# Gated linear attention in a hybrid layer: scaled queries ahead of the masks, both output parts summed by TensorE, gates ahead of the evictions

## The chip, the cores and the metric

The kernel runs on one core of one Trainium2 chip. The metric is the device time of one execution in microseconds (us). The core has five engines that run their own instruction streams and meet through semaphores: TensorE (PE, matmuls; PEld is its weight load), VectorE (DVE), ScalarE (ACT), GpSimd (POOL) and SyncE (SP, which issues DMAs).

## The reference, cut to what matters

Two layers (DEPTH = 2) of a mixer run over 1280 tokens: 1024 latent tokens and 256 prompt tokens, ten tiles of 128. Each layer has one input projection, three groups of heads (attention A, differential attention B, gated linear attention C) and one output projection. The change is in group C and in the end of the projection, where C's queries, keys and gates are made:

```python
g_f = split_heads(log_sigmoid(c_lr[..., :16] @ c_w_f + c_b_f) / 16.0, C_HEADS)   # g_b likewise from the other 16 columns

def step(s, inp):                       # one chunk of 64 tokens; one scan per direction
    qc, kc, vc, gc = inp
    cum = jnp.cumsum(gc, axis=-2)
    q_t = qc * jnp.exp(cum)
    k_t = kc * jnp.exp(-cum)
    a = jnp.where(mask, jnp.einsum('bhid,bhjd->bhij', q_t, k_t), 0.0)
    o = jnp.einsum('bhid,bhde->bhie', q_t, s) + jnp.einsum('bhij,bhje->bhie', a, vc)
    last = cum[..., -1:, :]
    s_new = jnp.exp(last)[..., 0, :, None] * s + jnp.einsum('bhjd,bhje->bhde', kc * jnp.exp(last - cum), vc)
    return s_new, o
...
return o_f + flip(o_b), s_f, s_b        # both directions summed
```

## The kernel before

Each layer is a row of blocks, and the engines meet at the end of every block: modulation, projection, GLA (`gla_block`), attention, output. There is no scheduler; each engine's instructions stand in the order in which the code writes them, and an engine runs them strictly in that order.

**End of the projection.** The projection is a list of products (`uses`), each 24 matmuls on TensorE, evicted from one of four PSUM banks by ScalarE. The last six (numbers 64 to 69, block "cT") make C's queries and keys, transposed: three pieces of 512, 512 and 256 tokens for queries, then the same for keys. Product i waits until product i-4 is evicted. Among them stand the gates: `gate_products` on TensorE (line 431: five groups, each of two token tiles; the first four groups before product 64, the fifth before product 66), `gate_softplus` on ScalarE (lines 510 to 518: Abs, Exp, Ln over all groups of a call, with a table load where the function changes), and a last combination on VectorE (line 666), which also frees the PSUM bank that the fifth group reuses. On ScalarE the softplus of the first four groups stands behind the eviction of product 64, that of the fifth behind the eviction of product 66.

**GLA, forward loop.** For every token tile t (both directions d in one pass), by engine, in the order of each engine's code:

- TensorE: turn the keys (line 762), scores (line 771), running sums of the gates of tile t+2 (line 748), state products (line 781), outputs within the chunk (line 792). The outputs wait for tile t's masks; what stands behind them, the turning of tile t+1, waits with them.
- ScalarE: copy the turned keys (line 854), the exponentials of tile t+1 (`exps`, lines 835 to 844), then wait for the outputs and copy them to SBUF (`oi`, line 858).
- VectorE: the masks of tile t (line 900, two instructions, from PSUM), the scaled queries and keys of tile t+1 (`scale_qk`: line 882, then lines 884 and 885), the state masks of tile t (line 909, four, from PSUM), two steps of the forward state (`advance`, line 890).
- GpSimd: the block-diagonal queries of tile t+1 (line 814, two), as soon as line 882 is done. The scores of tile t+1 wait for them.

**GLA, backward loop.** Tile by tile from the last one, VectorE makes two steps of the backward state (line 890) and TensorE multiplies both directions' states by the scaled queries (line 802, four matmuls, eight rows in the trace, two PSUM banks in turn). VectorE adds `oi` (`join`, line 921) two tiles later, and that frees the PSUM bank. ScalarE, meanwhile free, copies the keys and queries of the attention (`split_hi`, lines 1028 to 1034), and GpSimd computes what is left of them (`split_lo`, lines 1045 and 1046).

Of the kernel before, what the change touches and what calls it, by code (L numbers as in the profile page):

```python
# [41 lines left out]
T = TS + TP  # L42
# [242 lines left out]
def projection_block(nc, l, io, per, oc, f, s):  # L285

    with ExitStack() as ctx:
# [39 lines left out]
        LR_AT = U_USE0 + 3  # L327
        GATES_AT = first_use[len(BLOCKS) - 1], first_use[len(BLOCKS) - 1] + 2
        pre = [tp[i // 2][:, (i % 2) * 4:(i % 2) * 4 + 4, :].rearrange("p k c -> p (k c)") for i in range(4)]
# [128 lines left out]
        def _(act):  # L458
# [69 lines left out]
            for i, (b, what, j) in enumerate(uses):  # L528
                if i == last_use[b] and b + 1 < len(BLOCKS):
                    for k in range(4, KD):  # L530
                        hi_w((b + 1) * KD + k)
                evacuate(i)
                if i == LR_AT:
                    act.wait_ge(s["p_lr"], 1)
                    for n in range(2):
                        first, end = n * KD, min((n + 1) * KD, T)
                        act.copy(per["lrT"][0:2 * RANK, first * P:end * P].rearrange("r (t p) -> r t p", p=P),
                                 tp[n][0:2 * RANK, 0:end - first, :]).then_inc(s["p_lrT"], 1)
                elif i == GATES_AT[0]:
                    gate_softplus(FIRST_GATES)  # L540
                elif i == GATES_AT[1]:
                    gate_softplus(LAST_GATES)
                if 0 < i <= Z_BLOCKS * T:
                    head_std(i - 1)
                if b == 0 and j + 2 < T:
                    hi_h(j + 2)
                    if j + 3 < T:
                        f.square(act, j + 3)
                if i == first_use[b] and b + 1 < len(BLOCKS):
                    for k in range(4):  # L550
                        hi_w((b + 1) * KD + k)
# [123 lines left out]
def gla_block(nc, l, io, per, mid, att, s):  # L675
# [6 lines left out]
    with ExitStack() as ctx:  # L682
# [24 lines left out]
        oc = mid["oc"]  # L707

        def slot0(t):
            return 0 if t < TS else NC_S + 1  # L710
# [31 lines left out]
        def _(pe):  # L742
# [51 lines left out]
            for n, t in enumerate(backward):  # L794
# [3 lines left out]
                if n >= 2:  # L798
                    pe.wait_ge(s["g_oc"], n - 1)
                for c in range(2):  # L800
                    for d in range(2):
                        mm = pe.matmul(cum_ps[n % 2][c * CHUNK:(c + 1) * CHUNK, 0:CV], qt[:, t, d, c * CHUNK:(c + 1) * CHUNK],
                                       st[:, d, slot0(t) + step_of(d, t, c), :], start=(d == 0), stop=(d == 1))
                mm.then_inc(s["g_inter"], 1)
# [20 lines left out]
        def _(act):  # L825
# [23 lines left out]
            for t in range(T):  # L849
# [8 lines left out]
                act.copy(oi[:, t, :], o_ps[:, 0:CV]).then_inc(s["g_oi"], 1)  # L858
            for u in ("A", "B"):
                split_hi(act, s, att, u, 0)  # L860

        @block.vector
        def _(dve):
# [30 lines left out]
            for t in range(T):  # L894
                b = t % 2
                for d in range(2):
                    dve.wait_ge(s["g_at"], 2 * t + d + 1)
                    if t >= 2:
# [3 lines left out]
                                      ALU.mult).then_inc(s["g_am"], 1)  # L902
                if t + 1 < T:
                    scale_qk(t + 1)
                dve.wait_ge(s["g_ds"], t + 1)
# [11 lines left out]

            def join(n):
                t = backward[n]
                dve.wait_ge(s["g_inter"], n + 1)  # L920
                dve.tensor_tensor(oc[:, t, :], cum_ps[n % 2][:, 0:CV], oi[:, t, :], ALU.add).then_inc(s["g_oc"], 1)

            dve.wait_ge(s["g_oi"], T)
            for n, t in enumerate(backward):
# [3 lines left out]
                if n == TP - 1:  # L928
                    dve.sem_inc(s["g_chain"], 1)
                if n >= 2:  # L930
                    join(n - 2)
            join(T - 2)
            join(T - 1)


# [997 lines left out]
```

## Time and profile before

| | us |
|---|---|
| median of 3 runs (lowest, highest) | 2284.24 (2280.51, 2285.55) |
| the profiled execution's own time | 2285.16 |
| its span in the trace | 2283.3 |
| PE, DVE, ACT, POOL busy | 2060.1, 1392.5, 867.7, 941.1 |

The span is the time from the first to the last recorded instruction; 1.9 us of the execution's own time lie around it. The program's loop runs every block twice, once per layer. In the trace the first layer's last six products stand at 400 to 438 us, its GLA at 439 to 515 us; the second layer's at 1542 to 1577 us and at 1578 to 1654 us.

### The profile page before, as it was taken

The numbers are of one execution on the slowest core, as the hardware profiler recorded it, in microseconds if no ns is written. First come the engines' busy times: TensorE is split into PE (matmuls) and PEld (weight loads), VectorE is DVE, ScalarE is ACT, GpSimd is POOL, SyncE is SP. The second block draws the span as 40 slices with busy tenths as digits, with TensorE's granted clock in tenths as the row PEclk, the third lists the DMA queues.
The fourth block names the chain that finished last, engine by engine and source line by source line (L and its number), as shares of the span: only waits on it lengthen the run. The fifth ranks groups of instructions, "written<-read, shape, count | busy, mean of one in ns | idle before, by whom it ended". The sixth has DMA issues, their size and how long they took to land. (4 is left out here: it accounts for less than half of the span.)

```text
span 2283.3 us, 29207 instructions
## 1 busy us (share of the span) xinstructions
PE 2060.1 (90%) x10801; PEld 1444.6 (63%) x10801; DVE 1392.5 (61%) x2320; ACT 867.7 (38%) x1804; POOL 941.1 (41%) x498
## 2 busy tenths in 40 slices
PE   3799999878999999979937999998799999999798
PEld 1678988655555555537715789886455555555386
DVE  1668300395788788876506683003967887888774
ACT  1432221433555555442114322214345555554421
POOL 0211111134888788840002111111348887887400
PEclk8999999898999999999959999998989999999899
DMA  7332222101111110024373322221011111110333
GB/s 279 106 120 77 75 81 68 35 2 43 20 20 27 27 20 20 14 82 139 102 273 106 120 77 75 81 68 35 2 43 20 20 27 27 20 20 14 109 117 106
DMA packets 188758, 154.99 MB, mean 68 GB/s; under 512 B 125180, under 2 KB 152256, under 8 KB 186560
## 3 DMA queue, kind: packets, MB, share of 16 engines
q1 hardware_dynamic: 185424, 152.56, 22.0%
q8 instruction: 88, 1.44, 0.3%
q10 hardware_dynamic: 3184, 0.47, 0.1%
q14 instruction: 62, 0.51, 0.1%
HBM read 114.58 MB, written 38.42 MB: 67 GB/s over the span
## 5 line engine op out<-in xcount | busy, mean ns | idle before, releaser
L1179 POOL TENSOR_TENSOR prob_sums<-prob_sums,probs 128x1024 f32<-128x1024 f32 x246 | 586.3, 2383 | 74.0 <-ACT probs L1344 45.9
L1344 ACT ACTIVATE probs<-scores 128x512 f32<-128x512 f32 x672 | 360.9, 604 | 375.3 <-PE scores L1239 159.5
L558 POOL TENSOR_TENSOR w_lo<-w_stage,w_hi 128x512 fp32r<-128x512 f32 (+2 forms) x112 | 131.1, 1202 | 782.8 <-ACT w_hi L468 782.8
L1395 DVE TENSOR_REDUCE neg_max_parts<-work 128x1 f32<-128x512 f32 (+1 forms) x640 | 395.9, 684 | 67.5 <-PE work L1217 62.1
L411 PE MATMUL z_acc<-w_hi,h_hi 128*128 128x512 f32 (+1 forms) x640 | 239.6, 374 | 13.2 <-DVE h_lo L577 8.9
L411 PE MATMUL z_acc<-w_lo,h_hi 128*128 128x512 f32 (+1 forms) x640 | 236.5, 370 | 0.0
L411 PE MATMUL z_acc<-w_hi,h_lo 128*128 128x512 f32 (+1 forms) x640 | 236.4, 369 | 0.0
L666 DVE SCALAR_TENSOR_TENSOR oc<-h_tr,oc 128x512 f32<-128x512 f32 x10 | 6.4, 692 | 333.6 <-ACT oc L516 333.6
L411 PE MATMUL z_acc<-h_hi,w_hi 128*128 128x512 f32 (+1 forms) x480 | 173.8, 362 | 0.0
L411 PE MATMUL z_acc<-h_hi,w_lo 128*128 128x512 f32 (+1 forms) x480 | 172.8, 360 | 0.0
L411 PE MATMUL z_acc<-h_lo,w_hi 128*128 128x512 f32 (+1 forms) x480 | 172.5, 359 | 0.0
L1427 DVE RECIPROCAL recip_sums<-work 128x512 f32<-128x512 f32 x32 | 107.5, 3358 | 79.9 <-PE work L1270 79.8
L1253 PE MATMUL att_out<-probs,vB 128*64 128x512 f32 x640 | 154.3, 602 | 0.6 <-DVE oa L1406 0.6
L1253 PE MATMUL att_out<-probs,vA 128*64 128x512 f32 x640 | 154.3, 603 | 0.0
L1176 POOL TENSOR_TENSOR prob_sums<-probs 128x1024 f32<-128x1024 f32 x32 | 76.4, 2387 | 173.8 <-ACT probs L1344 173.8
L1236 PE MATMUL scores<-qTA,kTA 128*128 128x512 f32 (+1 forms) x352 | 143.7, 410 | 2.1 <-ACT probs L1344 1.1
L411 PEld LDWEIGHTS z_acc<-w_hi,h_hi 128*128 128x128 f32 x640 | 121.9, 190 | 35.7 <-DVE h_lo L577 10.5
L1237 PE MATMUL scores<-qT2A,kTA 128*128 128x512 f32 (+1 forms) x352 | 136.1, 389 | 0.0
L411 PEld LDWEIGHTS z_acc<-w_hi,h_lo 128*128 128x128 f32 x640 | 121.7, 190 | 19.8
L411 PEld LDWEIGHTS z_acc<-w_lo,h_hi 128*128 128x128 f32 x640 | 122.0, 191 | 18.4
L1217 PE MATMUL work<-kTA,qTA 128*128 128x512 f32 (+1 forms) x416 | 126.7, 404 | 7.1 <-DVE qTA L1381 3.9
L1239 PE MATMUL scores<-qT2B,kTB 128*128 128x512 f32 (+1 forms) x352 | 120.8, 417 | 8.0 <-ACT probs L1344 8.0
(237 smaller groups left out, 3689.6 us busy)
## 6 DMA issues: line engine op xcount, KB each, us to landing
w_stage<-in_w_in SPq DMA_DIRECT2D x80, 256.0 KB, 3.1
mod_w<-in_w_mod SPq DMA_DIRECT2D x16, 1024.0 KB, 14.1
z_scratch<-z_out SPq DMA_DIRECT2D x60, 256.0 KB, 2.0
cv<-u_scratch SPq DMA_DIRECT2D x20, 512.0 KB, 6.4
mod_w<-in_w_mod SPq DMA_DIRECT2D x16, 512.0 KB, 20.9
u_scratch<-z_out SPq DMA_DIRECT2D x32, 256.0 KB, 2.0
out_y_sample<-y_tiles SPq DMA_DIRECT2D x16, 512.0 KB, 5.1
q_rawA<-z_scratch SPq DMA_DIRECT2D x16, 320.0 KB, 4.3
```

The costliest lines, as they stand in the source:

```text
L411: mm = pe.matmul(acc, w_ap if w_first else h_ap, h_ap if w_first else w_ap, start=(k == 0 and q == 0), stop=(k == KD - 1 and q == 2))
L558: pool.tensor_tensor(w_lo[:, n % RING, 0:cols], stage[:, n % STAGES, 0:cols], w_hi[:, n % RING, 0:cols].bitcast(F32), ALU.subtract).then_i ...
L1176: ins = pool.tensor_tensor(a, pr[:, (n - 1) % NPB, :], pr[:, n % NPB, :], ALU.add)
L1179: ins = pool.tensor_tensor(a, a, pr[:, n % NPB, :], ALU.add)
L1217: mm = pe.matmul(bank[:, x * SEQ:x * SEQ + n], qT[u][0:rows, tile_rows(t)], kT[u][0:rows, k0:k0 + n], start=True, stop=True)
L1236: pe.matmul(out, kT[u][:, keys], qT[u][:, q], start=True, stop=False)
L1237: mm = pe.matmul(out, kT2[:, keys], qT2[u][:, q], start=False, stop=True)
L1239: mm = pe.matmul(out, kT[u][:, keys], qT2[u][:, q], start=True, stop=True)
L1253: mm = pe.matmul(ob[rows, :], v[u][:, j, :], probs[:, q], start=(j == 0), stop=(j == KT_S - 1))
L1344: act.activation(pr[:, n % NPB, c * NB:(c + 1) * NB], sc[m % SCORE_BANKS][:, :], ACT.Exp, scale=SCALE[u]).then_inc(s["a_exp"], 1)
L1395: dve.tensor_reduce(dst, src, AX_X, ALU.max, negate=True).then_inc(s["a_wkdve"], 1)
L1427: dve.reciprocal(rs[:, :], wk[sums_use(p) % WORK_BANKS][:, :]).then_inc(s["a_wkdve"], 1)
```

## The change

Three things are edited. In the projection the gates move: on ScalarE each softplus call stands ahead of the eviction of its place instead of behind it, and the fifth group (TensorE's products and ScalarE's softplus) stands at product 68 instead of product 66. In GLA's forward loop `scale_qk(t + 1)` stands ahead of tile t's masks. In GLA's backward loop TensorE also multiplies `oi` by a slice of the identity and adds it in PSUM, so that the sum is done there; VectorE's `join` is gone, and ScalarE copies the sum to `oc`, with the two `split_hi` calls now standing among these copies.

```diff
--- before.py
+++ after.py
@@ -325,7 +325,7 @@
 
         V_BLOCK = [kind for kind, _, _ in BLOCKS].index("cv")
         LR_AT = U_USE0 + 3
-        GATES_AT = first_use[len(BLOCKS) - 1], first_use[len(BLOCKS) - 1] + 2
+        GATES_AT = first_use[len(BLOCKS) - 1], first_use[len(BLOCKS) - 1] + 4
         pre = [tp[i // 2][:, (i % 2) * 4:(i % 2) * 4 + 4, :].rearrange("p k c -> p (k c)") for i in range(4)]
         soft = [oc5[:, i, :] for i in range(T // 2)]
         FIRST_GATES, LAST_GATES = range(4), range(4, T // 2)
@@ -529,6 +529,10 @@
                 if i == last_use[b] and b + 1 < len(BLOCKS):
                     for k in range(4, KD):
                         hi_w((b + 1) * KD + k)
+                if i == GATES_AT[0]:
+                    gate_softplus(FIRST_GATES)
+                elif i == GATES_AT[1]:
+                    gate_softplus(LAST_GATES)
                 evacuate(i)
                 if i == LR_AT:
                     act.wait_ge(s["p_lr"], 1)
@@ -536,10 +540,6 @@
                         first, end = n * KD, min((n + 1) * KD, T)
                         act.copy(per["lrT"][0:2 * RANK, first * P:end * P].rearrange("r (t p) -> r t p", p=P),
                                  tp[n][0:2 * RANK, 0:end - first, :]).then_inc(s["p_lrT"], 1)
-                elif i == GATES_AT[0]:
-                    gate_softplus(FIRST_GATES)
-                elif i == GATES_AT[1]:
-                    gate_softplus(LAST_GATES)
                 if 0 < i <= Z_BLOCKS * T:
                     head_std(i - 1)
                 if b == 0 and j + 2 < T:
@@ -705,6 +705,8 @@
         ds_ps = [ps("ds0"), ps("ds1")]
         block = ctx.enter_context(nc.Block())
         oc = mid["oc"]
+
+        HI_AT = {0: "A", 4: "B"}
 
         def slot0(t):
             return 0 if t < TS else NC_S + 1
@@ -798,9 +800,11 @@
                 if n >= 2:
                     pe.wait_ge(s["g_oc"], n - 1)
                 for c in range(2):
+                    rows = slice(c * CHUNK, (c + 1) * CHUNK)
+                    pe.matmul(cum_ps[n % 2][rows, 0:CV], per["ident"][:, rows], oi[:, t, :], start=True, stop=False)
                     for d in range(2):
-                        mm = pe.matmul(cum_ps[n % 2][c * CHUNK:(c + 1) * CHUNK, 0:CV], qt[:, t, d, c * CHUNK:(c + 1) * CHUNK],
-                                       st[:, d, slot0(t) + step_of(d, t, c), :], start=(d == 0), stop=(d == 1))
+                        mm = pe.matmul(cum_ps[n % 2][rows, 0:CV], qt[:, t, d, rows], st[:, d, slot0(t) + step_of(d, t, c), :],
+                                       start=False, stop=(d == 1))
                 mm.then_inc(s["g_inter"], 1)
 
         @block.gpsimd
@@ -856,8 +860,12 @@
                     exps(t + 1)
                 act.wait_ge(s["g_o"], t + 1)
                 act.copy(oi[:, t, :], o_ps[:, 0:CV]).then_inc(s["g_oi"], 1)
-            for u in ("A", "B"):
-                split_hi(act, s, att, u, 0)
+
+            for n, t in enumerate(backward):
+                if n in HI_AT:
+                    split_hi(act, s, att, HI_AT[n], 0)
+                act.wait_ge(s["g_inter"], n + 1)
+                act.copy(oc[:, t, :], cum_ps[n % 2][:, 0:CV]).then_inc(s["g_oc"], 1)
 
         @block.vector
         def _(dve):
@@ -893,6 +901,8 @@
             scale_qk(0)
             for t in range(T):
                 b = t % 2
+                if t + 1 < T:
+                    scale_qk(t + 1)
                 for d in range(2):
                     dve.wait_ge(s["g_at"], 2 * t + d + 1)
                     if t >= 2:
@@ -900,8 +910,6 @@
                     dve.tensor_tensor(am[:, b, d, :, :], at_ps[d][:, 0:CV].rearrange("p (h i) -> p h i", h=C_HEADS),
                                       per["tri64"][:, d, :].unsqueeze(1).broadcast_to([P, C_HEADS, CHUNK]),
                                       ALU.mult).then_inc(s["g_am"], 1)
-                if t + 1 < T:
-                    scale_qk(t + 1)
                 dve.wait_ge(s["g_ds"], t + 1)
                 for c in range(2):
                     for d in range(2):
@@ -915,11 +923,6 @@
                 for c in range(2):
                     advance(0, t, c)
 
-            def join(n):
-                t = backward[n]
-                dve.wait_ge(s["g_inter"], n + 1)
-                dve.tensor_tensor(oc[:, t, :], cum_ps[n % 2][:, 0:CV], oi[:, t, :], ALU.add).then_inc(s["g_oc"], 1)
-
             dve.wait_ge(s["g_oi"], T)
             for n, t in enumerate(backward):
                 advance(1, t, 1)
@@ -927,10 +930,6 @@
                 dve.sem_inc(s["g_bwd"], 1)
                 if n == TP - 1:
                     dve.sem_inc(s["g_chain"], 1)
-                if n >= 2:
-                    join(n - 2)
-            join(T - 2)
-            join(T - 1)
 
 
 KT = (PAST + DEC_SEQ + SEQ) // P
```

What stands where, on the engines that are waited for. First VectorE in one turn of the forward loop; `a_masked` are the masks, `ob<-cqT` and the two `k_scaled` are `scale_qk`, `states<-ds` the state masks, `states<-states` the two steps of the state. Before:

```order
L890 SCALAR_TENSOR_TENSOR states<-states,exp_last 128x256 x2
L900 TENSOR_TENSOR a_masked<-at,tri_by_chunk 128x256 x2
L882 SCALAR_TENSOR_TENSOR ob<-cqT,exps 128x256
L884 TENSOR_TENSOR k_scaled<-ckT,exps 128x256
L885 TENSOR_TENSOR k_scaled<-ckT,exps 128x256
L909 TENSOR_TENSOR states<-ds,bdmask 128x256 x4
```

The same turn on VectorE now:

```order
L898 SCALAR_TENSOR_TENSOR states<-states,exp_last 128x256 x2
L890 SCALAR_TENSOR_TENSOR ob<-cqT,exps 128x256
L892 TENSOR_TENSOR k_scaled<-ckT,exps 128x256
L893 TENSOR_TENSOR k_scaled<-ckT,exps 128x256
L910 TENSOR_TENSOR a_masked<-at,tri_by_chunk 128x256 x2
L917 TENSOR_TENSOR states<-ds,bdmask 128x256 x4
```

The masks of tile t stand behind the three scalings of tile t+1, and so behind whatever those wait for; nothing else moved in the turn.

ScalarE at the end of GLA before, with the semaphores that each row waits for; `ob<-gla_o` is the copy of the outputs, the CASTs are `split_hi` of A and of B:

```order
L858 COPY ob<-gla_o 128x256 [waits g_o]
L1028 CAST k_stackA<-k_rawA 128x12x64 [waits a_rawA]
L1029 CAST q_stackA<-q_rawA 128x10x64
L1034 CAST q_stackA<-q_rawA 128x10x64
L1032 CAST k_stackB<-k_rawB 128x12x32 [waits a_rawB]
L1032 CAST k_stackB<-k_rawB 128x12x32
L1033 CAST q_stackB<-q_rawB 128x10x32
L1034 CAST q_stackB<-q_rawB 128x10x32
```

The same place on ScalarE now:

```order
L862 COPY ob<-gla_o 128x256 [waits g_o]
L1027 CAST k_stackA<-k_rawA 128x12x64 [waits a_rawA]
L1028 CAST q_stackA<-q_rawA 128x10x64
L1033 CAST q_stackA<-q_rawA 128x10x64
L868 COPY oc<-cum 128x256 [waits g_inter] x4
L1031 CAST k_stackB<-k_rawB 128x12x32 [waits a_rawB]
L1031 CAST k_stackB<-k_rawB 128x12x32
L1032 CAST q_stackB<-q_rawB 128x10x32
L1033 CAST q_stackB<-q_rawB 128x10x32
L868 COPY oc<-cum 128x256 [waits g_inter] x6
```

Ten copies of the sums have come in, four of them ahead of B's casts. They replace ten additions on VectorE.

## Rows read from the trace of the kernel before

**Rows 1.** Timeline of DVE: start us, us, what, count, [idle before, releaser]; one forward turn.

```profile
466.80 0.76 DVE L900 TENSOR_TENSOR a_masked<-at,tri_by_chunk 128x256 f32<-128x256 f32 x2
467.47 0.42 DVE L882 SCALAR_TENSOR_TENSOR ob<-cqT,exps 128x256 f32<-128x256 f32 x1
...
468.13 1.26 DVE L885 TENSOR_TENSOR k_scaled<-ckT,exps 128x256 f32<-128x256 f32 x1
469.32 1.40 DVE L909 TENSOR_TENSOR states<-ds,bdmask 128x256 f32<-128x256 f32 x4
...
471.80 0.76 DVE L900 TENSOR_TENSOR a_masked<-at,tri_by_chunk 128x256 f32<-128x256 f32 x2
```

**Rows 2.** Timeline of POOL in the same turn.

```profile
467.96 2.33 POOL L814 TENSOR_TENSOR q_blockdiag<-ob,bdmask 128x512 f32<-128x512 f32 x2 [2.67 <-DVE ob L882]
```

**Rows 3.** Timeline of PE, first layer's forward loop: tiles 0, 1 and 9.

```profile
448.60 1.15 PE L792 MATMUL gla_o<-cv,a_masked 64*64 64x64 f32 x32
...
450.04 1.08 PE L771 MATMUL at<-q_blockdiag,k_scaled 128*64 128x256 f32 x8
...
490.46 1.08 PE L771 MATMUL at<-q_blockdiag,k_scaled 128*64 128x256 f32 x8 [0.55 <-POOL q_blockdiag L814]
...
492.63 1.15 PE L792 MATMUL gla_o<-cv,a_masked 64*64 64x64 f32 x32
```

**Rows 4.** Timeline of ACT: the end of the exponentials of tile 1.

```profile
445.79 0.91 ACT L844 ACTIVATE exps<-cum,last_cum 128x64 f32<-128x64 f32 x4
```

**Rows 5.** Timeline of DVE: scaled queries of tile 2, masks and state masks of tile 9.

```profile
452.44 0.43 DVE L882 SCALAR_TENSOR_TENSOR ob<-cqT,exps 128x256 f32<-128x256 f32 x1 [0.33 <-ACT exps L844]
...
491.82 0.76 DVE L900 TENSOR_TENSOR a_masked<-at,tri_by_chunk 128x256 f32<-128x256 f32 x2
492.67 1.42 DVE L909 TENSOR_TENSOR states<-ds,bdmask 128x256 f32<-128x256 f32 x4
```

**Rows 6.** Timeline of PE: first layer, products 65 to 69 (last matmul of 65 and 69, first of 68 and 69).

```profile
413.90 0.39 PE L411 MATMUL z_acc<-h_lo,w_hi 128*128 128x512 f32 x1
417.85 2.04 PE L431 MATMUL h_tr<-gate_w,lrT 33*128 33x256 f32 x4 [3.56 <-DVE oc L666]
...
429.82 0.39 PE L411 MATMUL z_acc<-h_hi,w_hi 128*128 128x512 f32 x1
...
435.26 0.28 PE L411 MATMUL z_acc<-h_hi,w_hi 128*128 128x256 f32 x1
...
438.01 0.28 PE L411 MATMUL z_acc<-h_lo,w_hi 128*128 128x256 f32 x1
```

**Rows 7.** Timeline of ACT in the same stretch: both softplus calls and what follows.

```profile
409.37 2.07 ACT L510 ACTIVATE oc<-h_tr 128x512 f32<-128x512 f32 x4
...
418.73 0.56 ACT L494 COPY cqT<-z_acc 128x512 f32<-128x512 f32 x1
...
424.82 0.60 ACT L510 ACTIVATE oc<-h_tr 128x512 f32<-128x512 f32 x1
...
430.83 0.57 ACT L494 COPY ckT<-z_acc 128x512 f32<-128x512 f32 x1
```

**Rows 8.** Timeline of PE, backward loop: turns 2 and 9 of layer one, turn 1 of layer two.

```profile
500.20 1.98 PE L802 MATMUL cum<-states,ob 128*64 128x256 f32 x8 [2.74 <-DVEq L927]
...
511.94 1.09 PE L802 MATMUL cum<-states,ob 128*64 128x256 f32 x8 [0.39 <-DVE oc L921]
...
1635.86 1.98 PE L802 MATMUL cum<-states,ob 128*64 128x256 f32 x8 [2.60 <-DVEq L927]
```

**Rows 9.** The line 802 over the whole trace: duration ns min/median/max.

```profile
L802 PE MATMUL cum<-states,ob x160: 379/402/689, 496.4 to 1653.5; 128*64 128x256 f32 x160
```

**Rows 10.** Timeline of DVE: the last addition of the first layer's GLA.

```profile
514.55 0.42 DVE L921 TENSOR_TENSOR oc<-cum,ob 128x256 f32<-128x256 f32 x1 [0.94 <-PE cum L802]
```

**Rows 11.** Windows: stretch, its us, busy us (instructions) of PE, PEld, DVE, ACT, POOL, granted clock, DMA.

```profile
465.00:470.00 5.00, 4.31 (x54) 3.02 (x54) 4.89 (x13) 2.56 (x12) 2.33 (x3) 1.00 0.00 0
...
500.00:503.00 3.00, 2.04 (x10) 0.87 (x11) 2.57 (x5) 0.00 (x0) 1.95 (x2) 0.50 0.06 12
```

## The prediction, made before the changed kernel was run

> **What bounds the kernel now.** I read the page's engine shares first and then went straight to the stretches that the edits touch, since a mean over the span says nothing about them. Per layer these are the last six products, GLA's forward loop and GLA's backward loop; all three stand alone between two meetings of the engines, so what one of them gains or loses reaches the end of the program at full price.
>
> The forward loop turns every 5.00 us (masks at 466.80 and at 471.80), and VectorE has no gap in it: 0.67 us of masks, 1.85 of scaling, 2.48 of state masks and steps [rows 1]. One of its instructions is long for a reason that isn't its own: the third scaling takes 1.26 us where its twin before it takes 0.42, and GpSimd's block-diagonal pair starts 0.17 us ahead of it [rows 1, 2]. So the loop is bound by VectorE. TensorE is busy 4.31 us of 5.00 at the full 2.4 GHz [rows 11]; ScalarE has time left.
>
> In the last six products TensorE stands still for 3.56 us before the fifth gate group, until VectorE has read the first group [rows 6], because ScalarE began its softplus only at 409.37, behind the eviction of product 64 [rows 7]. After that the fifth group's four rows take 2.04 us and the next product starts at the lower clock.
>
> The backward loop's turn is 1.48 us at the end (1.09 of TensorE and 0.39 of waiting for the addition), after a slow start in which the clock stands at 0.50, that is 1.2 GHz [rows 8, 11].
>
> **The gates: 6.4 us less per layer.** New order on TensorE: products 66 and 67 follow 65 without a gap, then the fifth group, then 68 and 69. A 512-column product takes 435.26 - 429.82 = 5.44 us, so one matmul 0.23; a 256-column one 438.01 + 0.12 - 435.26 = 2.87; the fifth group at the full clock about half of 2.04, say 1.02 (an estimate from the same row) [rows 6]. The last matmul then starts at 413.90 + 0.23 + 2.87 + 5.44 + 1.02 + 5.44 + 2.75 = 431.65 instead of 438.01: 6.36 earlier. The softplus of the first four groups (9.36 us, from 409.37 to 418.73) now starts about 12 us earlier, right behind the gate products, so the bank that the fifth group wants is free long before 422; the eviction of 64 that waits behind it is not wanted before product 68. The call for the fifth group takes 6.0 us (424.82 to 430.83) [rows 7] and lies beside products 68 and 69, 8.3 us; without that cover ScalarE would end later by what sticks out. Bounds: nothing if the gap only moves, 7 if the whole stretch runs at the full clock. I take 6.4 for both layers.
>
> **Scaling ahead of the masks: 12.4 us more per layer.** The amount of VectorE's work is the same, so the order alone decides, and it closes a ring. The masks of tile t now stand behind the scaling of t+1; this waits for the exponentials of t+1; ScalarE makes those after it has copied the turned keys of t; TensorE turns them only behind the outputs of t-1; and the outputs wait for the masks of t-1. Until now the masks came first, so the outputs, the turning and the exponentials ran beside VectorE's state masks and steps and were ready in time. The ring from rows: from the start of one tile's outputs to the first scaling of the tile after next 452.44 - 448.60 = 3.84 us, and that row shows the scaling waiting for just this chain [rows 3, 5]; scaling up to the next VectorE instruction 469.32 - 467.47 = 1.85 [rows 1], still with the long third one, since GpSimd starts on the first scaling as before; masks up to the start of the outputs 492.63 - 491.82 = 0.81 [rows 3, 5]. Together 6.50 us, against 5.00. State masks and steps, 2.48, fit into the 3.84.
>
> Start and end: the exponentials of tile 1 end at 446.70 [rows 4]; scaling then, masks of tile 0 at 448.59, outputs at 449.40. Eight turns later, at 501.40, the outputs of tile 8 start. Tile 9 has no scaling ahead of it: outputs to scores 450.04 - 448.60 = 1.44, scores to state masks 492.67 - 490.46 = 2.21 [rows 3, 5]. Its state masks start at 505.05 instead of 492.67: 12.4 later. The second layer has the same rows.
>
> **The clock in the new ring: 2.4 us more per layer, bounds 0 and 9.6.** TensorE's 4.31 us of work per turn leave 2.2 us of idle in one piece, just ahead of outputs and turning. In this trace 2.60 us of idle after the forward loop's end are followed by eight rows in 1.98 us instead of 1.09 in the second layer [rows 8], a sign of the lower clock; 0.55 us of idle in the present loop leave it at 1.00 [rows 3, 11]. 2.2 lies between, nearer to the first. A turn caught at the lower clock pays about 0.8 of the 1.44 us of outputs and turning (1.98 against 1.09), 1.2. None of eight: 0; all: 9.6. I take two, since at the lower clock TensorE's work fills the turn, and in the backward loop the clock came back after such work [rows 8].
>
> **The sum in PSUM: 0.8 us less per layer, bounds 3.3 less and 1.7 more.** VectorE loses ten additions, and its two steps per tile run on alone. TensorE gets six matmuls a turn for four, twelve rows for eight. One row lasts 0.379 us at best and 0.689 at worst [rows 9], so consecutive starts are (1.09 - 0.38) / 7 = 0.10 apart at the full clock and (1.98 - 0.69) / 7 = 0.184 at the lower one [rows 8]: a turn of 1.2 or 2.2 us, and TensorE becomes the bound. The first two turns keep their places after the forward loop, as the long second step is GpSimd's doing, whose first half is unmoved. From 500.20, nine turns, of which 2.5 at the lower clock (an estimate: the present loop is low at 500 to 503 [rows 11], and fuller work should bring the clock back sooner): 5.5 + 7.8 us, a tail of 0.3 and ScalarE's last copy of 0.4 give 514.2 against 514.97 [rows 10]. All turns fast: 511.7; five slow: 516.7. The copies cost nothing else: B's casts stand ahead of the fifth, which TensorE wants only before its seventh turn, two turns (2.4 us) later; what the casts took beyond that would be lost once. GpSimd's half of B comes later with them, but is wanted only in the attention. No DMA is moved.
>
> **Sum.** Per layer -6.4 + 12.4 + 2.4 - 0.8 = +7.6, twice 15.2. The profiled execution took 2285.2 us (span 2283.3), 0.9 above the median: 2285.2 + 15.2 = 2300.4, as a median 2299.5 us.
>
> **Rivals.** *The clock falls in every turn.* For: the idle recurs at each turn, and the one comparable wait in the second layer is followed by the lower clock [rows 8]. Against: TensorE's work then fills the whole turn, which brings the clock back. All eight turns pay: 9.6 per layer instead of 2.4, 2314 us. The Trainium skill ("TensorE: Matmul & The Clock Gate", HAM oscillation) describes a loop that is throttled again by its own wait in every turn; by that this rival is the rule, and the present trace has no such loop to compare with.
>
> *VectorE stays the bound and the sum is faster.* If the exponentials were ready when the steps end, the turn would stay at 5.00 us, and only gates and sum in PSUM would count: 2285.2 - 14.4 - 0.9 = 2270 us. For: VectorE has no gap now [rows 1]. Against: the chain of 3.84 us starts with the masks' end and VectorE has only 2.48 us to fill it; the point from which this decides is a ring 1.5 us shorter.
>
> *The long third scaling gets short* (0.42 for 1.26), because GpSimd starts later than it. The ring is 5.66, the idle 1.35, no clock is lost; forward +4.8, per layer -2.4: 2279.5 us. Against: GpSimd waits 2.67 us for the first scaling [rows 2] and will start as soon as now.
>
> **How the numbers follow.** The ring of 6.5 us with a few slow turns: 0.71, by itself 2290 (no slow turn, best backward loop) to 2307 (five slow turns of eight, +3.6 per layer). Every turn slow: 0.13. VectorE stays the bound: 0.07. Short third scaling: 0.09, half of it within 0.2% (about 4.6 us, what a measurement of this kernel can tell from no change). Faster is then 0.07 + 0.04, the same 0.05 and a little for the lower tail of the first, slower the rest. The range goes from 2289, the first case's lower bound, to 2313, short of every turn slow.
>
> **What would show it.** In the profile after: the wait of 3.56 us before line 431 gone and the last product about 6 us earlier; masks 6.5 us apart; an idle of about 1.4 us on VectorE before the first scaling in each turn, released by the last exponential; waits of TensorE's outputs for the masks, about 2 us each; granted clock below 1.00 in parts of the forward loop; backward turns of 1.2 us on TensorE. Masks 5.0 us apart would make the prediction wrong, as would a third scaling of 0.4 us or a stretch of softplus that ScalarE ends after product 69.

## The result, and the profile after

| | before | after |
|---|---|---|
| median us, runs of one comparison (4 each) | 2282.38 | 2304.00 |
| lowest, highest | 2279.81, 2285.55 | 2300.41, 2305.55 |
| profiled execution, its span | 2285.16, 2283.3 | 2303.34, 2301.7 |
| PE, DVE, ACT, POOL busy | (as above) | 2072.9, 1384.7, 875.9, 941.7 |

The ratio is 1.0089, 95% interval 1.0075 to 1.0103: the change makes the kernel 20 us slower (0.0089 x 2282). Forecast were 15.2 us more, 2299.5 us, with a range from 2289 to 2313.

Where it went, as the lengths of the stretches between two meetings of the engines, in us (first layer, second layer; from the first row of each stretch in the timelines of PE and DVE):

| stretch | before | after | difference |
|---|---|---|---|
| first gate group to GLA's first matmul | 42.72, 40.09 | 33.47, 35.11 | -9.25, -4.98 |
| from there to the state masks of tile 9 | 53.67, 54.13 | 71.63, 70.23 | +17.96, +16.10 |
| from there to the attention's first matmul | 22.62, 22.53 | 20.96, 23.08 | -1.66, +0.55 |

These sum to 18.7 us, the spans differ by 18.4; all the rest together makes -0.3.

**One forward turn after the change**, timeline of DVE (line 890 is the first scaling, 893 the third, 910 the masks, 917 the state masks, 898 the steps):

```profile
457.47 0.43 DVE L890 SCALAR_TENSOR_TENSOR ob<-cqT,exps 128x256 f32<-128x256 f32 x1 [1.60 <-ACT exps L848]
...
458.15 1.26 DVE L893 TENSOR_TENSOR k_scaled<-ckT,exps 128x256 f32<-128x256 f32 x1
459.33 0.74 DVE L910 TENSOR_TENSOR a_masked<-at,tri_by_chunk 128x256 f32<-128x256 f32 x2
460.00 1.40 DVE L917 TENSOR_TENSOR states<-ds,bdmask 128x256 f32<-128x256 f32 x4
461.43 1.01 DVE L898 SCALAR_TENSOR_TENSOR states<-states,exp_last 128x256 f32<-128x256 f32 x2
464.04 0.43 DVE L890 SCALAR_TENSOR_TENSOR ob<-cqT,exps 128x256 f32<-128x256 f32 x1 [1.60 <-ACT exps L848]
...
471.67 0.43 DVE L890 SCALAR_TENSOR_TENSOR ob<-cqT,exps 128x256 f32<-128x256 f32 x1 [2.67 <-ACT exps L848]
```

The same stretch on PE (794 outputs, 764 turning the keys, 773 scores, 750 running sums, 783 state products):

```profile
460.13 1.15 PE L794 MATMUL gla_o<-cv,a_masked 64*64 64x64 f32 x32 [2.32 <-DVE a_masked L910]
461.21 0.44 PE L764 MATMUL gla_tr<-ident,k_scaled 128*128 128x128 f32 x2
...
466.69 1.97 PE L794 MATMUL gla_o<-cv,a_masked 64*64 64x64 f32 x32 [2.32 <-DVE a_masked L910]
...
469.21 1.98 PE L773 MATMUL at<-q_blockdiag,k_scaled 128*64 128x256 f32 x8
...
474.33 1.15 PE L794 MATMUL gla_o<-cv,a_masked 64*64 64x64 f32 x32 [0.59 <-DVE a_masked L910]
```

And ACT between (862 copies the outputs, 858 the turned keys, 839 to 848 are the exponentials):

```profile
461.32 0.37 ACT L862 COPY ob<-gla_o 128x256 f32<-128x256 f32 x1 [3.95 <-PE gla_o L794]
461.68 0.37 ACT L858 COPY k_by_token<-gla_tr 128x256 f32<-128x256 f32 x1
...
463.03 0.91 ACT L848 ACTIVATE exps<-cum,last_cum 128x64 f32<-128x64 f32 x4
```

The ring can be walked in these rows: outputs at 460.13, keys turned at 461.21, copied at 461.68, exponentials done at 463.94 (463.03 + 0.91), first scaling at 464.04 (3.91 us after the outputs), masks at 465.90 (1.86 later), next outputs at 466.69 (0.79 later). That is 6.56 us a turn, where one took 5.00 [rows 1]. VectorE, without a gap before, now stands still for 1.60 us, and TensorE for 2.32: no engine is the bound, the order of the waits is. The outputs at 466.69 take 1.97 us for 1.15, and their turn, up to the next first scaling at 471.67, 7.63.

The granted clock (the number after the five engines; 1.00 is 2.4 GHz, 0.50 is 1.2) in a fast turn, in a slow one, in the first layer's gates and from GLA's start to its last state masks:

```profile
457.50:464.00 6.50, 4.18 (x58) 2.93 (x54) 4.87 (x11) 2.56 (x11) 2.33 (x2) 1.00 0.01 3
466.70:472.80 6.10, 6.10 (x48) 4.27 (x50) 3.36 (x9) 2.57 (x11) 0.79 (x2) 0.50 0.00 0
...
395.40:428.90 33.50, 32.80 (x166) 27.34 (x165) 3.22 (x5) 18.97 (x28) 1.07 (x2) 1.00 0.01 4
428.90:500.60 71.70, 50.69 (x515) 34.11 (x517) 49.34 (x111) 25.58 (x110) 23.33 (x20) 0.83 0.14 28
```

In the gates, the wait of 3.56 us [rows 6] is gone. PE's fifth group and GLA's first matmul, then ACT's first Abs, the eviction of product 64 behind the softplus and the fifth group's Abs:

```profile
418.54 1.13 PE L431 MATMUL h_tr<-gate_w,lrT 33*128 33x256 f32 x4
...
428.92 0.27 PE L745 MATMUL gla_tr<-ident,post 128*16 128x128 f32 x1 [0.71 <-PEq L287]
```

```profile
396.68 0.60 ACT L510 ACTIVATE oc<-h_tr 128x512 f32<-128x512 f32 x1 [0.73 <-PE h_tr L431]
...
407.10 0.57 ACT L494 COPY cqT<-z_acc 128x512 f32<-128x512 f32 x1
...
419.77 0.60 ACT L510 ACTIVATE oc<-h_tr 128x512 f32<-128x512 f32 x1 [0.53 <-PE h_tr L431]
```

### The profile page after: what moved, and what is told of

Same layout as the page of the kernel before. It is cut to its first block and busy times, and to the rows that moved or that the text cites. A ratio compares the mean times of both kernels' runs of the same rounds, so it can differ in the third digit from the quotient of the medians.

```text
span 2301.7 us, 29365 instructions
## 1 busy us (share of the span) xinstructions
PE 2072.9 (90%) x10881; PEld 1456.3 (63%) x10881; DVE 1384.7 (60%) x2300; ACT 875.9 (38%) x1824; POOL 941.7 (41%) x498
```

## The experiments: which edit costs what

The theory: scaling ahead of the masks closes a ring of waits, and this edit alone costs more than the whole change loses; gates and sum gain. The rivals: the sum or the gates cost the time; the clock does; or scaling first is dear in itself. Each ratio below is against runs of the kernel before on the same chip, and is turned into us with a time of 2283.

**The scaling alone** (in the kernel before):

```diff
                 b = t % 2
+                if t + 1 < T:
+                    scale_qk(t + 1)
                 for d in range(2):
...
-                if t + 1 < T:
-                    scale_qk(t + 1)
                 dve.wait_ge(s["g_ds"], t + 1)
```

> The kernel before with one edit, the scaling of the next tile put ahead of this tile's masks. Ring theory: the loss is in this edit alone and larger than the net loss of the whole change. The changed kernel's forward loops took 17.96 and 16.10 us longer than before; both together +34 us, so about 2316 us against the 2282 of before, with a turn of about 6.6 us, 7.6 where the clock is low, and no effect in the gates. Rival that the sum in PSUM or the new place of the gates costs the time: this kernel within 0.2% of before, 2278 to 2287 us. Rival that most of the loss is the clock and not the wait chain: turns of 5 us where the clock is 1.00, under 2295 us.

Measured: 2313.62 us, ratio 1.0134 (1.0120 to 1.0149), +31 us. The forward stretches take 71.43 and 73.01 us, near those of the changed kernel (71.63, 70.23), and in the first layer the waits are the same; timeline of DVE, where line 882 is the first scaling:

```profile
463.87 0.43 DVE L882 SCALAR_TENSOR_TENSOR ob<-cqT,exps 128x256 f32<-128x256 f32 x1 [2.67 <-ACT exps L844]
...
470.44 0.43 DVE L882 SCALAR_TENSOR_TENSOR ob<-cqT,exps 128x256 f32<-128x256 f32 x1 [1.60 <-ACT exps L844]
```

The second layer has more slow turns than that, five of eight, of 7.14 to 7.50 us; the other three take 6.56 or 6.57. The loss belongs to this edit.

**The gates alone**:

```diff
-GATES_AT = first_use[len(BLOCKS) - 1], first_use[len(BLOCKS) - 1] + 2
+GATES_AT = first_use[len(BLOCKS) - 1], first_use[len(BLOCKS) - 1] + 4
...
+                if i == GATES_AT[0]:
+                    gate_softplus(FIRST_GATES)
+                elif i == GATES_AT[1]:
+                    gate_softplus(LAST_GATES)
                 evacuate(i)
...
-                elif i == GATES_AT[0]:
-                    gate_softplus(FIRST_GATES)
-                elif i == GATES_AT[1]:
-                    gate_softplus(LAST_GATES)
```

> The kernel before with the gates' edits alone: the fifth group two products later and both softplus calls ahead of the evictions. From the changed kernel's gate stretches (9.25 us shorter in the first layer, 4.98 in the second) 14 us less, about 2269 us; from the prediction's term 12.8 less. If the gap of 3.56 us only moved to a later place, or if the gates' gain in the changed kernel came from elsewhere, within 0.2% of before.

Measured: 2266.66 us, ratio 0.9936 (0.9923 to 0.9949), -15 us. The gate stretches take 33.46 and 33.47 us; the rest of the layer is as before.

**The sum in PSUM alone** (the backward loop's lines of the change, nothing of the others):

```diff
+                    pe.matmul(cum_ps[n % 2][rows, 0:CV], per["ident"][:, rows], oi[:, t, :], start=True, stop=False)
...
+                act.copy(oc[:, t, :], cum_ps[n % 2][:, 0:CV]).then_inc(s["g_oc"], 1)
...
-                dve.tensor_tensor(oc[:, t, :], cum_ps[n % 2][:, 0:CV], oi[:, t, :], ALU.add).then_inc(s["g_oc"], 1)
```

> The kernel before with the sum of the outputs' two parts done by TensorE in PSUM and copied by ScalarE, nothing else. The prediction's term: 1.6 us less over both layers, bounds 6.6 less and 3.4 more; the changed kernel's backward loops (with state masks 9 to attention 1.66 us shorter, 0.55 longer) say about 1 us less. So within 0.2% of before. Rival that the sum is what slows the changed kernel: over 10 us slower.

Measured: 2279.94 us, ratio 0.9985 (0.9972 to 0.9997), -3.4 us, inside the bounds; state masks 9 to attention 21.05 and 22.11 us, 1.57 and 0.42 less than before.

**The changed kernel with the scaling back behind the masks**:

```diff
                 b = t % 2
-                if t + 1 < T:
-                    scale_qk(t + 1)
                 for d in range(2):
...
+                if t + 1 < T:
+                    scale_qk(t + 1)
                 dve.wait_ge(s["g_ds"], t + 1)
```

> The changed kernel with the scaling of the next tile put back behind this tile's masks, so that gates and sum remain. Ring theory: the forward loop turns every 5.0 us again and the whole loss goes, about 2268 us (2304 less 34, or 2282 less 13). Rival that the loss is the sum's or the gates': it stays above 2290 us.

Measured: 2268.35 us, ratio 0.9931 (0.9918 to 0.9945), -16 us. The forward stretches are back at 53.97 and 54.68 us. The three edits alone sum to +13 us (31 - 15 - 3), the whole change to +20; each has an interval of about 3 us to both sides, and a part of the difference is chance: with the gates left as before, the stretch of the gates was 42.72, 40.09 us in one profile and 40.10, 38.52 in the profile of the scaling alone. What is left of the 7 us is not assigned.

## The experiments: is it the ring, and what is in it

**The ring opened at another link.** Scaling stays ahead of the masks; TensorE turns the keys of t+1 ahead of the outputs of t, and ScalarE copies them and makes the exponentials ahead of its copy of the outputs:

```diff
                 mm.then_inc(s["g_ds"], 1)
+                if t + 1 < T:
+                    turn_keys(t + 1)
                 pe.wait_ge(s["g_am"], 2 * t + 2)
...
+                if t + 1 < T:
+                    keys_and_exps(t + 1)
                 act.wait_ge(s["g_o"], t + 1)
                 act.copy(oi[:, t, :], o_ps[:, 0:CV]).then_inc(s["g_oi"], 1)
```

> The changed kernel, scaling still ahead of the masks, with the ring opened at another link: TensorE turns the keys of the next tile ahead of this tile's outputs, and ScalarE copies those keys and makes their exponentials ahead of its copy of the outputs. Ring theory: no link from the masks of one tile to the scaling of the tile after next is left, VectorE is the bound again, the turn goes back to about 5.0 us, and the time to that of gates and sum alone, 2268 us. Rival that scaling ahead of masks is dear in itself (its instructions get longer, or GpSimd's work is late): the turn stays above 6 us and the time above 2290 us.

Measured: 2268.40 us, ratio 0.9935 (0.9920 to 0.9951). Timeline of DVE (899 is the first scaling) and of PE (763 turning, 799 outputs):

```profile
461.96 0.42 DVE L899 SCALAR_TENSOR_TENSOR ob<-cqT,exps 128x256 f32<-128x256 f32 x1
...
466.97 0.42 DVE L899 SCALAR_TENSOR_TENSOR ob<-cqT,exps 128x256 f32<-128x256 f32 x1
```

```profile
463.96 0.44 PE L763 MATMUL gla_tr<-ident,k_scaled 128*128 128x128 f32 x2 [0.47 <-DVE k_scaled L902]
464.62 1.15 PE L799 MATMUL gla_o<-cv,a_masked 64*64 64x64 f32 x32 [0.23 <-DVE a_masked L919]
```

The turn is 5.01 us again and VectorE has no gap, with the scaling where the change put it. So the order of VectorE's work costs nothing by itself; what cost was the turning, with ScalarE's copy and exponentials, standing behind the outputs.

**A shorter link.** The changed kernel, keys scaled first and queries last, so that GpSimd's pair doesn't start beside the third scaling (ScalarE also waits for the scaled queries before it overwrites their exponentials, here and in the two later kernels with the keys first):

```diff
+                dve.tensor_tensor(kt[:, b, 0, :, :], k, ex[:, b, 1, :, :], ALU.mult)
+                dve.tensor_tensor(kt[:, b, 1, :, :], k, ex[:, b, 2, :, :], ALU.mult).then_inc(s["g_mul"], 1)
                 dve.scalar_tensor_tensor(out=qt[:, t, :, :], in0=q, scalar=float(C_DK) ** -0.5, in1=ex[:, b, 0, :, :],
                                          op0=ALU.mult, op1=ALU.mult).then_inc(s["g_qt"], 1)
-                dve.tensor_tensor(kt[:, b, 0, :, :], k, ex[:, b, 1, :, :], ALU.mult)
-                dve.tensor_tensor(kt[:, b, 1, :, :], k, ex[:, b, 2, :, :], ALU.mult).then_inc(s["g_mul"], 1)
```

> The changed kernel with only the order of the scaling changed: keys first, scaled queries last. Ring theory: the scaling is one of the ring's links, so 0.84 us less in it is 0.84 less in the turn, 5.7 us; over nine turns and two layers 15 us less, about 2288 us, some less where the shorter idle of TensorE also saves slow turns. If the ring is not closed by VectorE's scaling, no difference: 2304 us.

Measured: 2281.80 us, ratio 1.0000 (0.9989 to 1.0010), 20 us less than the changed kernel. Timeline of DVE (891 is the first scaling) and of PE:

```profile
457.93 0.43 DVE L891 TENSOR_TENSOR k_scaled<-ckT,exps 128x256 f32<-128x256 f32 x1 [1.59 <-ACT exps L849]
...
463.64 0.43 DVE L891 TENSOR_TENSOR k_scaled<-ckT,exps 128x256 f32<-128x256 f32 x1 [1.59 <-ACT exps L849]
```

```profile
465.46 1.15 PE L794 MATMUL gla_o<-cv,a_masked 64*64 64x64 f32 x32 [1.38 <-DVE a_masked L911]
```

The turn is 5.71 us: 0.86 less, the scaling's own 0.84. VectorE waits as long as before: what it saves inside a ring it doesn't keep as idle time, the turn gets shorter. More was won than expected (2288): the forward stretches, 61.91 and 61.11 us, are 9.7 and 9.1 shorter, of which eight turns of 0.86 make 6.9; the rest is for the most part slow turns that didn't come. From 455 to 485 us the clock stays at 1.00, with 1.38 us of idle a turn:

```profile
455.00:485.00 30.00, 22.97 (x286) 15.88 (x282) 21.53 (x58) 13.96 (x60) 10.60 (x11) 1.00 0.01 1
```

In the second layer it fell once in the loop, after an idle of 1.47 us and the outputs at 1587.48. The scores behind them (line 773 on PE) take 1.93 us for 1.08, and that turn 5.84:

```profile
1589.02 1.93 PE L773 MATMUL at<-q_blockdiag,k_scaled 128*64 128x256 f32 x8
```

**Keys first with the ring open**: both edits together.

> As the kernel with the turning ahead, and in the scaling the two keys come first and the scaled queries last, so that GpSimd's block-diagonal pair does not start beside the third scaling. Ring theory with a loop bound by VectorE: the third scaling takes about 0.42 us for 1.26, the turn falls to about 4.2 to 4.5 us, some 5 us less per layer than the kernel with the turning ahead, about 2256 us. If the long third scaling is the operation's own and not GpSimd's doing, the time is that of the kernel with the turning ahead, 2268 us.

Measured: 2260.72 us, ratio 0.9908 (0.9894 to 0.9922), -21 us: the fastest version here, faster than both kernels. The forward stretches, 50.03 and 49.83 us, are 4.0 and 4.5 less than with the ring open alone (54.04, 54.32); in some turns VectorE waits 0.16 to 0.24 us for exponentials or state products, so the 5 us hoped for are not quite reached.

**Keys first, scaling behind the masks**:

> Gates and sum, the scaling behind the masks, and in the scaling the keys first and the scaled queries last. It tells what of the 2260.7 us of the best kernel so far is due to the order in the scaling and what to the scaling ahead of the masks with the turning ahead. If VectorE's 0.84 us of blocked time is all: about 2260 us here too, with turns of about 4.2 to 4.5 us. If the scaled queries, which are last here, make GpSimd's pair and the scores late: turns of 4.7 to 5.0 us and 2264 to 2269 us, and the scaling ahead is worth something once the ring is open.

Measured: 2269.56 us, ratio 0.9951 (0.9934 to 0.9968). No gain over the kernel with the scaling back; forward 54.37 and 55.61. GpSimd's pair has moved, and so has what it lengthens. POOL, PE and DVE of this kernel, then POOL and DVE of the fastest one:

```profile
465.84 2.04 POOL L818 TENSOR_TENSOR q_blockdiag<-ob,bdmask 128x512 f32<-128x512 f32 x2 [3.08 <-DVE ob L893]
```

```profile
468.02 1.08 PE L773 MATMUL at<-q_blockdiag,k_scaled 128*64 128x256 f32 x8 [0.87 <-POOL q_blockdiag L818]
```

```profile
467.22 1.46 DVE L899 SCALAR_TENSOR_TENSOR states<-states,exp_last 128x256 f32<-128x256 f32 x2
```

```profile
462.06 2.04 POOL L823 TENSOR_TENSOR q_blockdiag<-ob,bdmask 128x512 f32<-128x512 f32 x2 [2.59 <-DVE ob L902]
```

```profile
461.90 0.75 DVE L920 TENSOR_TENSOR a_masked<-at,tri_by_chunk 128x256 f32<-128x256 f32 x2
462.56 1.41 DVE L927 TENSOR_TENSOR states<-ds,bdmask 128x256 f32<-128x256 f32 x4
464.00 1.00 DVE L908 SCALAR_TENSOR_TENSOR states<-states,exp_last 128x256 f32<-128x256 f32 x2
```

With the scaling behind the masks, the pair reaches into the two steps (1.46 us for 1.00 in one turn, 1.16 in the next). It also comes late, as the second case of the expectation had it: the scores wait 0.87 us for it in one turn and 0.57 in the next, and the state masks 0.30 us for TensorE in every other turn. The turns take 5.11 and 4.82 us. With the scaling ahead, the pair lies but for 0.1 us beside masks and state masks, which read one input from PSUM and take their usual 0.75 and 1.41 us, and the turns take 4.63 and 4.28. Between the two kernels lie 0.9951 against 0.9908, about 10 us. They differ in the place of the scaling and in that of the turning; the turning ahead with the scaling behind the masks was not run, so the 10 us are the worth of both together.

**TensorE's idle filled.** The changed kernel with matmuls whose result is unused, first eight a turn, then four:

```diff
                 mm.then_inc(s["g_ds"], 1)
+                for _ in range(8 if t else 0):
+                    pe.matmul(o_ps[:, CV:NB], per["ident"][:, :], per["cv"][:, t, :], start=True, stop=True)
                 pe.wait_ge(s["g_am"], 2 * t + 2)
```

> The changed kernel with eight more matmuls in each turn of the forward loop, between the state products and the outputs, where TensorE is idle for 2.3 us; their result is used by nothing. Theory that the turns of 7.6 us are TensorE's lower clock after its idle: the clock stays at 1.00, all turns take 6.6 us, some 4 us less per layer, about 2295 us. Rival that the long turns are something else, or that TensorE's work is on the path there: the same time or longer, 2304 to 2320 us.

Measured: 2313.89 us, ratio 1.0139 (1.0121 to 1.0157), the rival's range, but not for its first reason. The filler's size was wrong: 3.72 us where 2.32 are idle, so TensorE itself is late, and every turn takes 7.83 us, though the clock stays at 1.00 (timeline of PE, then the window over the loop):

```profile
459.42 3.72 PE L787 MATMUL gla_o<-cv,ident 128*128 128x256 f32 x16
```

```profile
444.00:500.00 56.00, 56.00 (x496) 42.30 (x496) 35.50 (x79) 17.91 (x77) 17.55 (x16) 1.00 0.01 2
```

With four:

> The changed kernel with four more matmuls in each turn of the forward loop instead of eight. Eight took 3.7 us where 2.32 were idle, and so lengthened every turn to 7.8 us while the clock stayed at 1.00; four take about 1.9 us and fit. Theory that the turns of 7.6 us are TensorE's lower clock after its idle: no slow turn, all turns 6.57 us, about 2295 us. Rival that the slow turns are no matter of the idle: 2304 us.

Measured: 2293.75 us, ratio 1.0053 (1.0036 to 1.0069), 8 us less than the changed kernel although TensorE does more. PE's rows in one turn, the window over its loop, and the changed kernel's window:

```profile
461.17 1.99 PE L787 MATMUL gla_o<-cv,ident 128*128 128x256 f32 x8
463.56 1.15 PE L796 MATMUL gla_o<-cv,a_masked 64*64 64x64 f32 x32 [0.40 <-DVE a_masked L912]
```

```profile
444.00:500.00 56.00, 52.16 (x543) 36.72 (x541) 42.32 (x96) 21.17 (x90) 18.66 (x16) 1.00 0.07 16
```

```profile
444.00:500.00 56.00, 39.22 (x424) 26.87 (x424) 39.30 (x89) 18.66 (x79) 18.43 (x16) 0.85 0.01 1
```

The clock stays at 1.00 from 444 to 500 us, where the changed kernel's mean is 0.85, and the forward stretches are 66.90 and 66.64 us: 4.73 and 3.59 less. This is the clock's share in the loop and at its end, measured by itself; the rest is the ring.

## The experiments: which half of the gates

**Softplus ahead of the evictions, the fifth group where it was** (the second part of the gates' diff alone):

> The kernel before with only the softplus calls put ahead of the evictions; the fifth gate group stays two products behind the others' place. Theory that the wait of 3.56 us before the fifth group came from the softplus queued behind an eviction: the first groups' bank is free long before the fifth group wants it, and the gates' whole gain comes, about 2267 us, as the kernel with both gate edits. Rival that the later place of the group is what does it: within 0.2% of before.

Measured: 2271.17 us, ratio 0.9951 (0.9932 to 0.9969), -11 us; the intervals of this kernel and of both edits together meet. The stretches are 36.64 and 33.44 us, at a mean granted clock of 0.91 and of 1.00, and the fifth group starts without a wait:

```profile
413.94 1.13 PE L431 MATMUL h_tr<-gate_w,lrT 33*128 33x256 f32 x4
```

**The fifth group later, the softplus still behind the evictions** (the first line of the gates' diff alone):

> The kernel before with only the fifth gate group put two products later; the softplus calls stay behind the evictions. Theory: TensorE's wait of 3.56 us goes here too, since the bank is read by then, but the fifth group's call of 6.0 us now begins behind the eviction of product 68 and has only the last product of 2.8 us beside it, so that about 3 us per layer stick out behind TensorE's last product: about 2273 us, half the gain of the kernel with both edits. Rival that the call is hidden in GLA's start anyway: about 2267 us.

Measured: 2281.54 us, ratio 0.9990 (0.9979 to 1.0002), no difference that can be told. Timeline of ACT (eviction of 68, start of the fifth group's call, eviction of 69) and of PE (GLA's first matmul):

```profile
427.73 0.59 ACT L494 COPY ckT<-z_acc 128x512 f32<-128x512 f32 x1 [6.13 <-PE z_acc L411]
428.21 0.61 ACT L510 ACTIVATE oc<-h_tr 128x512 f32<-128x512 f32 x1
...
434.22 0.35 ACT L494 COPY ckT<-z_acc 128x256 f32<-128x256 f32 x1
```

```profile
434.88 0.37 PE L743 MATMUL gla_tr<-ident,post 128*16 128x128 f32 x1 [4.32 <-PEq L287]
```

The wait before the fifth group is gone, but ScalarE's call of 6.0 us now starts when only the last product is left to cover it, and TensorE stands still for 4.32 us in front of GLA instead, 3.6 over the usual 0.72 (expected: 3). The stretches of the gates are 38.63 and 37.07 us, between those of before and of both edits; the time is 8 us above what was expected of it, of which the longer wait explains 1; the rest stays open.

## Why the prediction was right, point by point

**The ring: right, and the size as well.** 6.50 us were forecast from rows of before, 6.56 measured, link by link 3.84, 1.85 and 0.81 against 3.91, 1.86 and 0.79. The forward stretch with the clock at 1.00 from 444 us on (66.90 and 66.64, half-filled idle) is 12.4 us longer than with the scaling back (53.97 and 54.68), and 12.9 longer than in the kernel before; forecast were 12.4. That the ring and not the order causes it is shown by the kernel that opens it elsewhere; that the scaling counts fully as a link of it, by the shorter scaling.

**The clock: right in the loop, short at its end.** Two slow turns of eight were taken, at 1.2 us each. Two came in each layer (in the first, the turns up to the first scalings at 450.90 and 471.67), at 1.07 us. That the count came true is in part luck: with the scaling alone the second layer had five slow turns. The term lacked the tail: in both layers the clock is low again when the outputs of tile 8 start (1.97 us at 494.03), behind an idle that is longer there, 2.96 us, because no running sums are left to make, and the way from there to the state masks of tile 9 had been costed at full clock: it takes 6.52 and 5.00 us for the forecast 3.65, and 3.66 with the idle half filled. In all 4.2 us per layer for 2.4, which is 3.5 of the difference between forecast and result.

**The gates: right, -6.4 for -7.1** in the mean of both layers. The second layer of the kernel with gates alone shows the term by itself, 40.09 to 33.47, -6.6. The first layer of before was 2.6 us longer still (42.72), the first layer after was not. Over all traces here the six stretches with the old gates average 40.5 us and the eighteen with both edits 34.3, 6.3 less. The term put the gain down to both edits; the runs put it down to the softplus' place (33.44 us with it alone, at a clock of 1.00) and show that the later group by itself is worth 5 us of the whole time at most (0.9979). Working in the call's cover, as the prediction did, was the point: with the group later and the call behind the eviction, 4.32 us of wait come back.

**The sum in PSUM: right in size, -0.8 for -0.6** (after) and -1.0 (alone), **but in part by luck.** The turn is 1.29 us, not 1.20, and B's casts on ScalarE delay the fifth copy as was allowed for. Timeline of ACT after (868 is the copy of the sum, 1031 to 1033 the casts):

```profile
512.61 0.37 ACT L868 COPY oc<-cum 128x256 f32<-128x256 f32 x1 [0.92 <-PE cum L806]
512.88 0.93 ACT L1031 CAST k_stackB<-k_rawB 128x384 fp32r<-128x384 f32 x2
...
514.42 0.37 ACT L868 COPY oc<-cum 128x256 f32<-128x256 f32 x1
...
516.94 0.37 ACT L868 COPY oc<-cum 128x256 f32<-128x256 f32 x1 [1.37 <-PE cum L806]
```

Three turns from 512.61 to 516.94 take 4.33 us instead of 3 x 1.29, so 0.46 is lost once. Against these errors stood another: 2.5 slow turns were taken, and in the first layer the clock is 1.00 from the second turn on (507.9 to 521.2 us). Its gain of 1.66 us is therefore to be held against the bound without slow turns, 3.3. In the second layer the clock is 0.52 from 1656.5 to 1661 us, and the stretch got 0.55 longer.

**The rivals.** That every turn is slow did not come: 2 of 8 were, and with the scaling alone 2 and 5 of 8. The Trainium skill ("TensorE: Matmul & The Clock Gate", HAM oscillation) describes a loop that its own wait throttles again in each pass; its waits, for DMA, are longer than this one. Here the wait of 2.32 us did so in a quarter of the turns, and the measurement decides. A bound VectorE fell with the first row. The short third scaling stayed away for the reason given, but its number was good: once the order in the scaling was changed, the turn was 5.71 us against the 5.66 of that rival. Its time was not reached: it had 4.8 us less than before, and that kernel's ratio is 1.0000. Its forward stretches are 8.2 and 7.0 us longer than before, where the rival had 4.8.

## What to carry to other kernels

Ahead of moving an instruction to an earlier place in an in-order queue, walk the chain that feeds it: if that chain passes through something that waits for the instruction now standing behind it, the move closes a ring. Where the sum of the ring's links is longer than the work of the engine that had been the bound, the turn becomes that sum. The move can still be good if the links on the other engines are moved too; here it took the other order in the scaling besides. A long call on an engine is costed together with the work that covers it: the later gate group moved alone lost its cover and with it the gain.

## What the runs showed of the hardware

GpSimd's pair of operations lengthened the VectorE operations with both inputs in SBUF that ran beside it: the third scaling took 1.26 us for 0.42, the two steps up to 1.46 for 1.00, while masks and state masks with one input in PSUM kept their times (0.75 and 1.41). The Trainium skill ("SBUF — State Buffer", SBUF: two separate sides) says that such a VectorE operation and a GpSimd operation exclude each other for the length of an instruction, if the GpSimd operation reads SBUF. This pair does, since its inputs are the scaled queries and a mask, and the trace agrees.

TensorE's clock fell in some turns of an otherwise even loop with 2.32 us of idle a turn (two, two, two and five of eight in the four layers traced). With 1.38 us it fell in none of the first layer's eight turns and in one of the second's, to 0.53 from 1589 to 1591 us. With 0.40 it fell in none from 444 to 500 us. It also fell, or not, in one and the same stretch of gates without any such idle; windows of the two layers' gates in one execution of the kernel with the scaling back (33.47 and 36.69 us long):

```profile
397.60:431.00 33.40, 32.73 (x165) 27.32 (x164) 3.22 (x5) 18.98 (x28) 1.00 (x2) 1.00 0.01 4
1526.20:1562.80 36.60, 35.91 (x165) 29.38 (x164) 3.22 (x5) 19.09 (x28) 0.96 (x2) 0.91 0.01 4
```

Over the nine kernels with both gate edits, that stretch took 33.5 us in twelve of eighteen layers, 35.0 to 35.1 in three and 36.7 in three. It can thus be 3.2 us longer or shorter for no edit, which limits how well the small terms of a single trace can be told.
